# Stick-breaking attention: the values of the tile in front moved behind the chunks in TensorE's queue

### Which function is being tuned?

```python
def stick_breaking_attention(q, k, v):
    b, s_len, h, dh = q.shape
    scale = dh ** -0.5
    outs = []
    for start in range(0, s_len, Q_BLOCK):
        end = start + Q_BLOCK
        ...
        z = jnp.einsum('bqhd,bkhd->bhqk', qb, kb,
                       preferred_element_type=jnp.float32) * scale
        ...
        mask = s_idx[None, :] < t_idx[:, None]
        log_fail = jnp.where(mask, jax.nn.log_sigmoid(-z), 0.0)
        after = lax.cumsum(log_fail, axis=3, reverse=True) - log_fail
        log_a = jax.nn.log_sigmoid(z) + after
        a = jnp.where(mask, jnp.exp(log_a), 0.0)
        outs.append(jnp.einsum('bhqk,bkhd->bqhd', a.astype(v.dtype), vb))
    return jnp.concatenate(outs, axis=1)
```

### What was edited?

In the loop over tiles pv_pair(p - 1) goes from ahead of the chunks to behind them. For c = 3 the mean that is taken in the last tile (last_mean) also comes ahead of it now. The last tile's own pv_pair(NP - 1) stays where it was, behind the loop.

```diff
                     tri_pair(p)
                     sums_pair(p)
-                    if p:
-                        pv_pair(p - 1)
+
                     if c < 3:
                         pieces(p)
                     elif p:
                         if p == NP - 1:
                             last_mean(6)
                         output_pieces(p)
+                    if p:
+                        pv_pair(p - 1)
                 pv_pair(NP - 1)
             output_pieces(NP)
```

### What does the profiler show before the change?

One profiled execution on the slowest core, in us unless ns is written; L12 is line 12 of the kernel. 1 busy time (PEld: TensorE's weight loads), 2 busy tenths in 40 slices (PEclk: granted clock), 3 DMA queues, 4 the chain that ended last, 5 costly groups with the idle time before them and its releaser, 6 DMA issues. The chain is left out here.

```text
span 2492.2 us, 28780 instructions
## 1 busy us (share of the span) xinstructions
PE 2310.0 (93%) x10276; PEld 1789.2 (72%) x10276; DVE 1604.9 (64%) x1865; ACT 1110.7 (45%) x1780; POOL 1182.3 (47%) x837
## 2 busy tenths in 40 slices
PE   8988876989999999999979997897899999999989
PEld 6865654767888887887755664574788888888767
DVE  7888883387665657557635666557866665444596
ACT  5245554354444443223136666525666662222341
POOL 1000000358887777877421111122777777777543
PEclk9989997999999999999989998998999999999999
DMA  3211000413334348874100000032366678965312
GB/s 130 64 33 33 25 19 7 169 51 117 140 150 169 123 165 321 335 278 177 51 17 26 17 18 26 5 135 85 153 256 263 241 277 313 375 267 229 111 49 85
DMA packets 89165, 342.90 MB, mean 138 GB/s; under 512 B 22400, under 2 KB 23168, under 8 KB 76096
## 3 DMA queue, kind: packets, MB, share of 16 engines
q1 hardware_dynamic: 88368, 336.65, 36.0%
q10 hardware_dynamic: 656, 4.41, 0.5%
HBM read 224.16 MB, written 116.27 MB: 137 GB/s over the span
## 5 line engine op out<-in xcount | busy, mean ns | idle before, releaser
L1053 PE MATMUL ps<-operand,turn_weights 128*128 128x512 f32 x3192 | 735.6, 392 | 16.3 <-POOL turn_weights L711 5.5
L1053 PEld LDWEIGHTS ps<-operand,turn_weights 128*128 128x128 f32 x3192 | 600.2, 188 | 150.6 <-issue 14.5
L711 POOL TENSOR_TENSOR turn_weights<-turn_raw,turn_weights 128x512 fp32r<-128x512 f32 (+1 forms) x330 | 444.4, 1357 | 225.3 <-ACT turn_weights L1481 224.7
L1053 PE MATMUL ps<-hidden_operand,turn_weights 128*128 128x512 f32 x2268 | 516.8, 389 | 3.1 <-issue 1.4
L673 POOL TENSOR_TENSOR weight_hi<-weight_raw,zero_col 128x1024 fp32r<-128x1024 f32 (+1 forms) x42 | 85.3, 2030 | 909.9 <-PE ps L959 411.2
L1053 PEld LDWEIGHTS ps<-hidden_operand,turn_weights 128*128 128x128 f32 x2268 | 424.9, 188 | 94.9 <-issue 5.0
L2651 DVE TENSOR_TENSOR branch_out<-ps,branch_out 128x1024 f32<-128x1024 f32 x172 | 210.5, 1224 | 203.2 <-PE ps L1053 202.2
L1481 ACT ACTIVATE turn_weights<-turn_raw 128x512 fp32r<-128x512 f32 (+1 forms) x330 | 204.9, 623 | 267.9 <-PE ps L1053 252.4
L794 PE MATMUL ps<-input_lo,weight_hi 128*128 128x512 f32 x720 | 228.4, 399 | 10.4 <-POOL weight_lo L675 6.2
L794 PE MATMUL ps<-input_hi,weight_hi 128*128 128x512 f32 x608 | 202.6, 415 | 24.6 <-DVE input_lo L2230 10.0
L794 PE MATMUL ps<-input_hi,weight_lo 128*128 128x512 f32 x608 | 191.1, 396 | 0.0
(11 more groups left out here) (345 smaller groups left out, 3516.5 us busy)
## 6 DMA issues: line engine op xcount, KB each, us to landing
hidden_operand<-hidden_kept SPq DMA_DIRECT2D x91, 1024.0 KB, 8.1
hidden_kept<-hidden_parts SPq DMA_DIRECT2D x54, 1024.0 KB, 8.8
hidden_kept<-hidden_parts SPq DMA_DIRECT2D x27, 1536.0 KB, 6.3
turn_raw<-w_ff SPq DMA_DIRECT2D x40, 512.0 KB, 4.2
turn_raw<-w_mlp SPq DMA_DIRECT2D x32, 512.0 KB, 4.3
turn_raw<-w_mlpd SPq DMA_DIRECT2D x32, 512.0 KB, 4.4
turn_raw<-w_ffd SPq DMA_DIRECT2D x20, 512.0 KB, 4.5
weight_raw<-w_out SPq DMA_DIRECT2D x16, 512.0 KB, 3.6
```

The lines of the kernel that those rows point to most:

```text
L711: pool_.tensor_tensor(place(p, 1), place(p, 1, WT) if raw is None else raw, bits(place(p, 0)), ALU.subtract).then_inc(s["st_lo"], 1)
L1053: ins = mm(PS[:, b, :], weights(p, w, k), tokens(p, a, k), start=(FRESH[p] and k == 0 and step == 0), stop=(k == n - 1 and step == 2), ski ...
```

### How long did it take before?

| what | value |
|---|---|
| median of three runs | 2490.73 us |
| the profiled execution's own time | 2493.92 us |
| its span in the profile | 2492.2 us |
| TensorE busy | 2310.0 us (93%) |
| TensorE busy from 1276 to 1640 us (the attention) | 323.67 us of 364 |
| VectorE busy there | 220.51 us |
| ScalarE busy there | 219.57 us |
| granted clock of TensorE, from 1445 to 1535 us | 1.00 |
| granted clock of TensorE, from 1535 to 1640 us | 0.89 |

### What happened to the run time?

Change in run time: +0.39%.

The changed kernel takes 2504.11 us (median of six runs, 2501.74 to 2506.21), the kernel before 2492.57 us (median of six, 2488.55 to 2495.61; the 2490.73 us from which the forecast counted is the median of three of them). The ratio is 1.0039 with a 95% interval of 1.0029 to 1.0049, so the change costs 7 to 12 us, 9.7 us by the ratio itself; the medians are 11.5 us apart. The prediction was 2496 us, with a range of 2488 to 2503, from 2.7 us less to 12.3 us more than the 2490.73 us that it started from. The profiled execution took 2504.41 us, its span is 2502.7 us (2492.2 before).

What follows compares the result with a forecast made beforehand. TensorE was taken to bound the stage, busy 82.93 of 90 us, so time moves only through waits. 4.8 + 1.4 + 1 - 1.7 = 5.5 us more gave 2496 us, range 2488 to 2503.

Steps and rivals of the forecast that it cites:

- no change beyond 0.3%: Whole kernel: time stays within 0.3%, chance 0.62, against 0.29 for slower and 0.09 for faster by over 0.3%.
- the earlier end of the chunks: Strongest other side: chunks end about 1.1 us earlier, VectorE reaches the next tile's splits sooner; about 2483 us (faster by over 0.3%: 0.09).
- The wait for the value tokens: Tiles 4 and 6, three head pairs: chunks wait about 1.0 and 0.6 us longer for ScalarE's copy; 4.8 us more.
- The wait of the last values: Last tile of a head pair: values of tile 10 now precede its values, so their wait for exponentials goes; minus 1.7 us.
- The head mean: Tile 2, or tile 3 for the last head pair: chunks need VectorE's copy of the head mean; 1.4 us more.
- The finished half: After tile 3's values, now ending just before the next scores, ScalarE reads the half; four times some 0.3, about 1 us more.

### Why was the prediction right on the side and too small in size?

The forecast was 5.5 us more, for the balance of the waits of TensorE's queue, and no change beyond 0.3% as the likeliest outcome. The kernel became slower by 0.29 to 0.49%, 9.7 us by the ratio. Its median of 2504.11 us lies 1.1 us above the end of the range, 2503 us; counted from the 2490.73 us at which the forecast started, the ratio gives 2500.4 us, within it. That the side was right is in part luck. Without tile 8, of which the forecast knew nothing, the traces have only 2.5 us of loss left, less than half of the 5.5; and with GpSimd's split held so that it did not meet VectorE's, the new order and the old stood at 0.9982 and 0.9980 of the kernel before.

**The main cause of the measured loss was missing from the sum.** With the values behind the chunks, the chunks of tile 7 end 1.0 us earlier. They release GpSimd's split of the next weights, which now starts 0.7 us before VectorE's split of tile 8 (1329.76 against 1330.48 us) instead of 0.3 us after it. VectorE's cast grows from 0.68 to 1.72 us and its low part from 2.80 to 3.27 us, TensorE waits 3.2 instead of 1.75 us, and its clock falls in all three head pairs. Tile 8 grows by 8.5 us over the three. With the values put first again in tile 7 alone the kernel went from a ratio of 1.0039 to the kernel before down to 1.0002, about 9 us, and with GpSimd's split merely held until VectorE was done, the order left as changed, it took 2489.2 us, 4.4 us under the kernel before beside it. The prediction named the earlier end of the chunks only as a possible gain, for VectorE's reads of them. These reads did wait less, 1.8 instead of 7.8 us, but the prediction did not ask who else is released by the chunks. For that GpSimd's own rows had to be set beside VectorE's; in the trace of before its 2.80 us low part among others of 1.22 us already showed the contention.

**How much of it is clock.** The extra waiting of TensorE in tile 8 is 0.67 + 2.56 - 1.75 = 1.48 us in head pair 0, and 1.5 us in each of the others, 4.4 us in all. That leaves 4.1 of the 8.5 us for matmuls at 1.2 GHz, by subtraction; the granted clock of tile 8 was 1.00, 0.83, 1.00 of full speed before and 0.74, 0.86, 0.86 after. The page "TensorE: Matmul & The Clock Gate" of the Trainium skill, section "What's actually happening", has these same two clocks, 1.2 GHz after idling and 2.4 GHz after sustained work. The trace agrees on the two levels, with matmuls of 512 columns every 0.43 us and every 0.23 us.

**The wait for the value tokens: right.** The prediction had the chunks of tiles 4 and 6 wait for a copy of the value tokens by ScalarE that the values had hidden, 4.8 us more over three head pairs. The wait grew from 2.2 to 7.1 us, 4.9 more. Tiles 4 and 6 grew by 6.3 us together, as in one head pair the 1.3 us gap was followed by slow matmuls (9.10 us for tile 4 against 7.5 in the other pairs). With the values put first again in these tiles alone the kernel took 2496.9 us, 6.5 us less than with the whole change.

**The wait of the last values, minus 1.7 us: wrong.** The prediction held that with the values of tile 10 between the chunks and the last tile's values, the last weights have more time, and that TensorE's wait for them goes. But in both orders the same work, the chunks and the values of tile 10, stands between the sums of tile 11 and its values; only their order differs. The wait was 1.7 and became 2.4 us; why it grew is open.

**The head mean, 1.4 us: did not come.** The prediction had the chunks wait for VectorE's copy of the mean of the heads, in tile 2 and, for the last head pair, tile 3. The trace after has no wait of TensorE's matmuls for that copy, and one of 0.3 us of a weight load; these tiles became 0.2 to 0.3 us shorter (8.12 to 7.92 us, 8.11 to 7.93 us, 6.00 to 5.67 us).

**The finished half, about 1 us: too large.** The prediction had ScalarE read the finished half of the output later, and TensorE wait for that. ScalarE did wait longer for it, 14.5 instead of 5.1 us, but TensorE's work of tile 5 went from 5.40 to 5.48 us in each of three pairs: 0.2 us. An idle engine that nobody waits for costs nothing.

**What came back.** The prediction had no gain in the last head pair. It is 2.8 us shorter. In its trace the same overlap goes the other way: GpSimd's split ends before a VectorE operation that it had stretched to 1.94 us and that now takes 1.23 us, and TensorE's slow clock ends sooner behind it. That overlap was read from the rows and not isolated by a run. With the change made in that pair alone the kernel was 4.5 us faster than before (ratio 0.9982, 0.9972 to 0.9991).

The sum as the traces have it: 8.5 for tile 8, 6.3 for tiles 4 and 6, minus 1.0 in all other tiles of the first three pairs, minus 2.8 in the last pair is 11.0 us. The spans differ by 10.5 us: the first scores came 1.3 us sooner in the trace after, and what stands behind them all is 0.7 us longer.

### What carries over to other kernels?

Moving work in one engine's queue moves the moment at which it releases every other engine: list who waits for the work that comes earlier, not only for the work that comes later. Where VectorE and GpSimd both work from SBUF, ask which of the two will start first beside the critical operation, and hold the one that has time to spare: here one wait put into GpSimd's queue, for weights needed only in the next head pair, was worth 5 us before the change and 14 us after it. Waiting can cost double when TensorE's clock falls behind it: in tile 8 the waits grew by 4.4 us over three head pairs and the time by 8.5 us.

### What did the runs show of the hardware?

GpSimd and VectorE did not slow each other gradually; one waited for the other's whole instruction. The stretched subtractions end 1.1 us behind GpSimd's operation each time (low part: 1333.94 behind 1332.85, 1335.50 behind 1334.42; last pair: 1606.47 behind 1605.40), the shorter cast 0.5 us behind it (1332.20 behind 1331.66). GpSimd pays likewise when it is second: its low part takes 3.26 us behind VectorE's and 2.35 us alone. VectorE's operations with one input in PSUM were not stretched under it: its reading of a chunk took 0.68 us from 1333.86 us, wholly beside GpSimd's low part (1332.93 to 1336.19 us), and its softplus 1.22 us from 1335.63 us, in part beside it. The page "SBUF — State Buffer" of the Trainium skill, section "Who interferes with whom", describes just this: an exclusive lock on a shared pair of ports, taken by whichever starts first for the whole instruction, and contended by copies and casts in a two-port mode and by VectorE instructions with two SBUF inputs where the GpSimd instruction reads SBUF. The cast at 1.72 us, the subtraction at 3.27 us and the unstretched operations agree with it.

Whether TensorE's clock fell after a gap varied from pair to pair and from run to run for the same gap. After a wait of 1.75 to 1.79 us in tile 8 it fell in 5 of 12 head pairs, over the four traces that have this wait (one in three before, two in three with the values first again in tiles 4, 6 and 7). After the 1.29 us gap of tile 4 it fell in 1 of 9, and after the waits of 0.67 and 2.56 us in 6 of 6.
